# Mixture-of-experts weight stream: two written-out blocks, paired loads, and a tail summed in banks

**Profiler page.** How to read it: one execution, slowest core, us unless ns; L and a number is a source line. 1 busy time by engine, 2 the same in 40 slices (tenths; PEclk the granted TensorE clock), 3 DMA queues, 4 the chain that set the end, 5 groups by cost and what they waited for, 6 DMA issues and landing times.

```text
span 1251.8 us, 15204 instructions
## 1 busy us (share of the span) xinstructions
PE 1211.6 (97%) x6150; PEld 591.3 (47%) x6150; DVE 426.7 (34%) x777; ACT 290.4 (23%) x475; POOL 20.4 (2%) x27
## 2 busy tenths in 40 slices
PE   9999999999899999999999999999999999999996
PEld 8989998988533333333333333333333333332332
DVE  6656657655322222222222222222222222222223
ACT  6796464554311000010100001100100000000002
POOL 1011002000000000000000000000000000000000
PEclk9999999999999999999999999999999999999999
DMA  9453445875799999999999999999999999999995
GB/s 337 169 175 130 142 185 210 279 284 203 282 429 427 397 421 427 428 428 428 428 429 428 429 429 429 427 429 428 428 429 430 428 427 429 428 428 427 430 426 221
DMA packets 56312, 455.98 MB, mean 364 GB/s; under 512 B 5072, under 2 KB 9552, under 8 KB 31696
## 3 DMA queue, kind: packets, MB, share of 16 engines
q1 hardware_dynamic: 56272, 455.41, 88.3%
HBM read 453.30 MB, written 1.05 MB: 363 GB/s over the span
## 4 chain that ended last, share of the span: by engine, by line
PE 73%; DMA 22%; DVE 2%; ACT 1%; SPq 1%; issue 0%; DVEq 0%
PE bank L906 26%; DMA ring<-in_w_gate_up 20%; PE bank L932 13%; PE bank L502 6%; PE bank L504 6%; PE bank L503 6%; PE bank L867 4%; PE bank L850 3%; PE bank L860 1%; PE bank L879 1%; PE bank L896 1%; DMA ring<-in_w_down 1%; DMA ring<-in_w_in 1%; PE bank L922 1%; DVE ring_split L1314 1%; PE bank L763 0%
## 5 line engine op out<-in xcount | busy, mean ns | idle before, releaser
L906 PE MATMUL bank<-ring,scr 128*64 128x512 f32 x2016 | 449.6, 596 | 19.5 <-DMA ring<-in_w_gate_up 17.9
L906 PEld LDWEIGHTS bank<-ring,scr 128*64 128x64 f32 x2016 | 137.8, 137 | 312.1 <-issue 260.2
L932 PE MATMUL bank<-ring,scr 128*64 128x512 f32 x992 | 226.5, 598 | 2.1 <-DMA ring<-in_w_down 2.1
L1685 DVE TENSOR_TENSOR xs<-bank,xs 128x512 f32<-128x512 f32 x128 | 82.3, 686 | 357.7 <-PE bank L867 357.7
L1217 ACT ACTIVATE scr<-scr 128x512 f32<-128x512 f32 x32 | 20.2, 630 | 558.3 <-DVE scr L1708 558.3
L932 PEld LDWEIGHTS bank<-ring,scr 128*64 128x64 f32 x992 | 65.7, 136 | 121.3 <-issue 113.6
L1314 DVE TENSOR_TENSOR ring_split<-ring,ring_split 128x1024 fp32r<-128x1024 f32 x88 | 106.3, 1221 | 48.2 <-ACT ring_split L986 47.3
L986 ACT ACTIVATE ring_split<-ring 128x1024 fp32r<-128x1024 f32 x88 | 92.2, 1059 | 69.0 <-PE bank L504 61.6
L1708 DVE TENSOR_SCALAR scr<-bank 128x512 f32<-128x512 f32 x32 | 22.1, 692 | 220.2 <-PE bank L906 220.2
L502 PE MATMUL bank<-hT_split,ring_split 128*128 128x256 f32 x320 | 91.2, 285 | 1.1 <-ACT ring L1000 0.8
L503 PE MATMUL bank<-xn_split,ring_split 128*128 128x256 f32 x320 | 90.3, 282 | 0.0
(11 more groups left out here) (248 smaller groups left out, 1022.4 us busy)
## 6 DMA issues: line engine op xcount, KB each, us to landing
ring<-in_w_gate_up SPq DMA_DIRECT2D x126, 2048.0 KB, 28.2
ring<-in_w_down SPq DMA_DIRECT2D x62, 2048.0 KB, 30.3
ring<-in_w_in SPq DMA_DIRECT2D x9, 2048.0 KB, 8.2
ring<-in_w_mem_kv SPq DMA_DIRECT2D x4, 2048.0 KB, 8.3
ring<-in_w_out SPq DMA_DIRECT2D x2, 2048.0 KB, 7.8
ring<-in_w_mem_q SPq DMA_DIRECT2D x2, 2048.0 KB, 8.2
ring<-in_w_mem_o SPq DMA_DIRECT2D x2, 2048.0 KB, 8.0
ring<-in_w_in SPq DMA_DIRECT2D x4, 512.0 KB, 7.2
```

Of the source, the lines that this page charges most:

```text
L906: ins = pe.matmul(bank[k // 2][SLOTS * (k % 2):SLOTS * (k % 2) + SLOTS, :], xe[:, (j + 1) % 2, 2 * (q % 2) + r, q // 2, :], w[:, r, HALF * ...
L932: ins = pe.matmul(bank[2][SLOTS * h:SLOTS * h + SLOTS, :], actT[:, P * r + SLOTS * q:P * r + SLOTS * q + SLOTS], w[:, r, HALF * h:HALF * h ...
L1685: ins = dve.tensor_tensor(part, bank[b + h][:, :], part, ALU.add)
```

**Timings so far.**

| what | us |
|---|---|
| device time, median of 3 | 1255.32 |
| the profiled execution: device time / span | 1253.57 / 1251.8 |
| TensorE busy in the span | 1211.6 (97%) |
| TensorE waiting for gate and up units, for down units (from 330 us on) | 17.9, 2.1 |
| 455.41 MB of the queue of loads, share of 16 engines' span | 88.3% |
| TensorE work of one steady step, sum of its pieces in the chain of waits | 27.8 |
| distance of two steps in the chain of waits | 58.7 |

**Computes.**

```python
def run_block(args):
    tok, g, e = args
    xb = xf[tok]
    hgu = xb @ w_gu[e] + b_gu[e]              # w_gu[e]: 1024 x 2048
    glu, lin = jnp.split(hgu, 2, axis=-1)
    glu = jnp.minimum(glu, SWIGLU_LIMIT)
    lin = jnp.clip(lin, -SWIGLU_LIMIT, SWIGLU_LIMIT)
    act = glu * jax.nn.sigmoid(SWIGLU_ALPHA * glu) * (lin + 1.0)
    y = act @ w_down[e] + b_down[e]           # w_down[e]: 1024 x 1024
    return y.astype(jnp.float32) * g[:, None]
...
x = x + moe_ffn(rms_norm(x, norm_ffn[l]), ...)
return rms_norm(x, norm_final)
```

**Patch.** Blocks 0 and 1 are both written out with ten places. From block 2 on, two units are loaded by one transfer into two neighbouring places; a gate and up pair has rows of 32 KB per partition (four weight rows together), a down pair two runs of 16 KB. The last two steps' units are loaded singly, the very last in four parts with a semaphore each. In the last two steps the residual (`xs` times the identity) and the spreads of the last two experts are accumulated in four banks, and the norm reads the banks.

```diff
-MOE_SLOT = [5, 6, 7, 1, 4, 2, 0, 3]
+MOE_SLOT = [6, 7, 4, 5, 0, 1, 2, 3]
+OPEN_BLOCKS = 2
...
+            def gate_up_rows(e, q):
+                rows = w_gate_up[0, e, HALF * (q // 2):HALF * (q // 2) + HALF, :]
+                return rows.rearrange("(p g j) n -> p g (j n)", g=2, j=2)[:, q % 2, :]
...
+            def load_wide(b, m, e, h):
+                sp.wait_ge(expert_used, 24 * b + m - 6)
+                to, arrived = pair_of(b, m)
+                sp.dma_start(to.rearrange("p g n -> p (g n)"), w_gate_up[0, e, HALF * h:HALF * h + HALF, :]
                              .rearrange("(p j) n -> p (j n)", j=4)).then_inc(arrived, 16)
...
+            def load_downs(b, m, e):
+                sp.wait_ge(expert_used, 24 * b + m - 6)
+                to, arrived = pair_of(b, m)
+                sp.dma_start(to, w_down[0, e, :, :].rearrange("(q p j) n -> p q (j n)", q=2, j=4)
+                             ).then_inc(arrived, 16)
...
-            with sp.Fori(1, middle + 1) as b:
-                steps(b, False, False)
...
+            with sp.Fori(OPEN_BLOCKS, middle + 1) as b:
+                steps(b, 0, STEPS)
...
+            steps(b, 0, STEPS - 2)
+            for m in range(16, 24):
+                sp.wait_ge(expert_used, 24 * b + m - 7)
+                if m < 20:
+                    to, arrived = tail_unit(m)
+                    sp.dma_start(to, gate_up_rows((STEPS * b + 3) % E, m - 16)).then_inc(arrived, 16)
...
+            for r in range(4):
+                sp.dma_start(to[:, D * r:D * r + D], rows[:, r, :]).then_inc(last_in[r], 16)
...
+            def last_steps(b, j, i):
+                turn_act(i)
+                turn_comb(i)
+                pe.wait_ge(y_ready, i)
+                pe.wait_ge(added, 2 * i - 2)
+                spread(i - 1, 0, (j - 1) % 2)
...
+                    if q == 1:
+                        pe.wait_ge(added, 2 * i - 1)
+                        spread(i - 1, 1, (j - 1) % 2)
+                        residual(0, 0)
+                    if q == 2:
+                        pe.wait_ge(comb_ready, i + 2)
+                        residual(0, 1)
+                pe.wait_ge(added, 2 * i)
+                residual(1, 0)
...
+                down_half(b, 6 * j + 8, bank[2], actT, 0)
+                turn_act(i + 1)
+                residual(1, 1)
+                down_half(b, 6 * j + 9, bank[2], actT, 1)
...
+                sum_spread(0, comb[:, j % 2, :], yb, False)
+                pe.wait_ge(actT_ready, i + 2)
+                down_half(b, 6 * j + 10, bank[0], last_actT, 0)
+                down_half(b, 6 * j + 11, bank[0], last_actT, 1, last_in)
+                sum_spread(1, comb[:, j % 2, :], yb, False)
...
+                for a in range(TT):
+                    sum_spread(a, last_comb, xg, True)
...
-            for a in range(TT):
-                dve.wait_ge(spread_full, 2 * n - 1 + a)
-                add_spread(a, (0, 6)[a])
...
-                dve.scalar_tensor_tensor(xn[:, a, :], xs[:, a, :], rinv, gfin, ALU.mult,
-                                         ALU.mult).then_inc(xn_ready, 1)
+                for h in range(2):
+                    at = slice(HALF * h, HALF * h + HALF)
+                    dve.scalar_tensor_tensor(xn[:, a, at], bank[4 + 2 * a + h][:, :], rinv, gfin[:, at],
+                                             ALU.mult, ALU.mult).then_inc(out_ready, 1)
```

More of the change, by code:

```diff
@@ L101, in head @@
     rows += [diff_subln.reshape(1, P).T,
-             norm_ffn.reshape(2, 2, P, 2).transpose(2, 1, 3, 0).reshape(P, KC)]
+             norm_ffn.reshape(2, P, 4).transpose(1, 2, 0).reshape(P, KC)]
     return np.ascontiguousarray(np.concatenate(rows, axis=1))
@@ L238, in layer @@
         bias_raw = scr[:, 3584:5120]
+        last_actT = glu
+        squares = scr[:, 2048:3072]
+        last_comb = scr[:, 0:T]
         same = scr[:, 2048:2304].rearrange("p (a k e) -> p a k e", a=TT, k=TOP_K)
@@ L273, in layer @@
         expert_in = [sem(f"expert_in{k}") for k in range(RING)]
+        tail_in = [sem(f"tail_in{m}") for m in range(16, 23)]
         extra_in, spare_in, final_gain_in = sem("extra_in"), sem("spare_in"), sem("final_gain_in")
@@ L276, in layer @@
         out_done = sem("out_done")
+        last_in = [sem(f"last_in{r}") for r in range(4)]
+        sum_full, half_squared, part_mean, out_ready = (
+            sem("sum_full"), sem("half_squared"), sem("part_mean"), sem("out_ready"))
         dve_step, act_step, filler_ready = sem("dve_step"), sem("act_step"), sem("filler_ready")
@@ L323, in expert_unit, with tail_unit @@
             if isinstance(b, int):
[L324 to L329, removed]
+                g = 6 * STEPS * b + m
+                if g % 10 >= 8:
+                    return ((extra, extra_in), (spare[:, :], spare_in))[g % 10 - 8] + (16 * (g // 10 + 1),)
+                slot = MOE_SLOT[g % 10]
+                return ring[:, slot, :], expert_in[slot], 16 * (g // 10 + 1)
+            slot = MOE_SLOT[(m - 2) % 8]
+            first = MOE_SLOT.index(slot - slot % 2)
+            earlier = len(range(first, 6 * STEPS * OPEN_BLOCKS + 4, 10)) - 3 * OPEN_BLOCKS
+            return ring[:, slot, :], expert_in[slot - slot % 2], 48 * b + 16 * ((m - 4) // 8 + 1 + earlier)
+        def tail_unit(m):
+            return ring[:, MOE_SLOT[(m - 2) % 8], :], tail_in[m - 16]
         def await_full(eng, n, b, g=0):
@@ L371, in by_columns, with down_rows, pair_of @@
                 return w.rearrange("(k p) n -> p k n", p=P)[:, :, c0:c0 + HALF]
+            def gate_up_rows(e, q):
+                rows = w_gate_up[0, e, HALF * (q // 2):HALF * (q // 2) + HALF, :]
+                return rows.rearrange("(p g j) n -> p g (j n)", g=2, j=2)[:, q % 2, :]
+            def down_rows(e, q):
+                return w_down[0, e, HALF * q:HALF * q + HALF, :].rearrange("(p j) n -> p (j n)", j=4)
             def load_gate_up(b, m, e, q):
                 to, arrived, _ = expert_unit(b, m)
-                sp.dma_start(to, w_gate_up[0, e, 256 * q:256 * q + 256, :]
-                             .rearrange("(p j) n -> p (j n)", j=2)).then_inc(arrived, 16)
+                sp.dma_start(to, gate_up_rows(e, q)).then_inc(arrived, 16)
             def load_down(b, m, e, q):
                 to, arrived, _ = expert_unit(b, m)
-                sp.dma_start(to, w_down[0, e, HALF * q:HALF * q + HALF, :]
-                             .rearrange("(p j) n -> p (j n)", j=4)).then_inc(arrived, 16)
[L383 to L391, removed]
+                sp.dma_start(to, down_rows(e, q)).then_inc(arrived, 16)
+            def pair_of(b, m):
+                _, arrived, _ = expert_unit(b, m)
+                slot = MOE_SLOT[(m - 2) % 8]
+                return ring[:, slot:slot + 2, :], arrived
+            def load_wide(b, m, e, h):
+                sp.wait_ge(expert_used, 24 * b + m - 6)
+                to, arrived = pair_of(b, m)
+                sp.dma_start(to.rearrange("p g n -> p (g n)"), w_gate_up[0, e, HALF * h:HALF * h + HALF, :]
+                             .rearrange("(p j) n -> p (j n)", j=4)).then_inc(arrived, 16)
+            def load_downs(b, m, e):
[3 more added lines that the diff above has]
+                             ).then_inc(arrived, 16)
             for n in range(UNITS):
@@ L443, in _ @@
                 if 18 <= n < 21:
-                    load_gate_up(0, n - 18, 0, n - 18)
-            sp.wait_ge(quarter_used, 4 * (U_MV + 2))
-            load_gate_up(0, 3, 0, 3)
-            def steps(b, first, last):
[L451 to L466, removed]
@@ L468, in _ @@
-            steps(0, True, False)
+                    m = (0, 1, 3)[n - 18]
+                    load_gate_up(0, m, 0, m)
+            for used, m in ((20, 5), (20, 2), (21, 6), (22, 4), (22, 7)):
+                if m == 2:
+                    sp.wait_ge(mo_read, MEM_HEADS)
+                    sp.dma_start(brow, b_router.partition_broadcast(P)
+                                 .rearrange("p a d -> p (a d)")).then_inc(late_in, 16)
+                sp.wait_ge(quarter_used, 4 * used)
+                load_gate_up(0, m, m // 4, m % 4)
@@ new lines, in open_steps @@
+            def open_steps(b):
+                for j in range(STEPS):
+                    for q in range(6):
+                        g = 24 * b + 6 * j + 4 + q
+                        if g < 8 or g == 9:
+                            continue
+                        if g == 8:
+                            sp.wait_ge(logit_full, 1)
+                        else:
+                            sp.wait_ge(expert_used, g - 9)
+                        if q < 4:
+                            load_gate_up(b, 6 * j + 4 + q, STEPS * b + j + 1, q)
+                        else:
+                            load_down(b, 6 * j + 4 + q, STEPS * b + j, q - 4)
@@ L469, in _ @@
+            def steps(b, first, last):
+                for j in range(first, last):
+                    for h in range(2):
```

(188 more changed lines are left out.)

**Predicted.** From 350 us on the transfers were taken to set the pace, with DMA full at about 428 GB/s. Pause -2.0, rate -3.0 and tail +3.5 gave -1.5 us, 1253.8 us, range 1247 to 1259 us.

**Effect.** New time over old: 0.9968, so close to no change.

The changed kernel took 1251.87 us (median of 11 runs, 1249.78 to 1253.43) beside 1255.21 us for the kernel before (11 runs). The ratio is 0.9968 with a 95% interval of 0.996 to 0.9976: 3.3 us faster. A second set of six runs gave 0.9968 again (0.9956 to 0.9981). The profiled execution took 1250.19 us with a span of 1248.5 us, 3.3 us less than the span before.

What follows compares the result with a forecast made beforehand.

Steps and rivals of the forecast that it cites:

- The pause: Loads at 420 to 440 us, where ten buffers shrink to eight: 2.7 us lost, of which 2.0 us come back.
- the margin kept for the pairs' need of two free places: At the switch to pairs, which need two free places at once: only 2.0 of the 2.7 us counted as regained.
- The rate: Gate and up loads: 32 KB rows save 9 in 1,225 ns, 0.77% of some 450 us, estimated as 3.0 us.
- TensorE behind the loads at the end: Last steps: waiting for whole pairs and four added residual products put TensorE about 4.5 us behind.
- The quartered last load: Last down unit, loaded in four parts: useless with TensorE behind; about 2.7 us more saved if TensorE keeps up.
- The closing: After the last product: sums in banks shorten the 8.6 us there by only about 1 us.
- The net loss of the tail: End of the kernel: TensorE's lag less the shorter closing, a loss of 3.5 us.
- The way to the other side: Longer rows bring nothing, the switch to pairs stalls, the tail's loss remains: 1258.5 us; slower by over 0.2% had 0.28.

**Why the prediction was right in direction and too small.**

The main cause of the measured 3.3 us is that the stream of expert weights ends 5.4 us earlier (1231.0 us instead of 1236.45 us). The stream sets the pace from about 350 us on, though TensorE waits for no load before 800 us, since it first uses up the full ring. The change takes out a pause of 2.6 us and raises its rate, worth 3.0 us. Part of that, 2.1 us net, is given back in the tail. The prediction had 1253.8 us, 1.5 us faster; 1251.87 us was measured, within its range, and faster by over 0.2% was the case it held likeliest (0.42).

- **The pause, forecast 2.0 us back.** Before, the loads had a pause when ten places shrank to eight after one block. Written out for two blocks, TensorE has worked off the surplus by the time of the switch. That fits an estimate from the stream's pace: two units are 9.8 us of loads, and four steps with 1.6 us of slack (29.4 us of loads less 27.8 us of TensorE) recover 6.4 us of it, which leaves 3.4 us short (2.6 us were measured), eight steps 12.8 us. With this alone the loads ran through at 426 GB/s, the stretch from the 25th to the 80th MB was 2.6 us shorter, and the kernel took 0.9986 of the time. Right; the margin kept for the pairs' need of two free places was not needed, as the changed kernel gained the same 2.6 us.
- **The rate, forecast 3.0 us from rows of 32 KB.** The estimate took a line through two mean packet sizes and got a fixed part of 9 ns per packet. In the trace 32 KB packets took 1,216 ns (median) and 16 KB packets 613 ns, which makes 10 ns. The stretch from the 80th to the 400th MB shrank from 748.9 to 745.9 us. With pairs kept but rows of 16 KB it was 749.2 us and the kernel ran at 0.9998 of the time before, so it is the row length and not the number of transfers. The Trainium skill, in "DMA: Bandwidth & Descriptors" (Why small descriptors are slow), tells of a fixed cost per packet inside the engine; no run here shows whether the 10 ns are that cost. The Trainium skill, in "DMA: Bandwidth & Descriptors" (Where 436 GB/s comes from), puts the ceiling of the ports into SBUF at 435.2 GB/s; the means of 428 and 432 GB/s over 200 us lie below it, while single stretches of 4 us read up to 451 GB/s, above it.
- **TensorE behind the loads at the end, forecast about 4.5 us.** Measured: it ends the last down product 8.2 us after the last load instead of 3.7 us, 4.5 us more. The size came out, but not by the steps given. The prediction held that the slack of a step does not win back what waiting for whole pairs costs. It does: with pairs and the tail of before TensorE had caught up (3.7 us). The added products alone did not put it behind either: with single loads and the new tail it was 4.1 us behind. Only together do the two exceed the slack. The terms named (up to 4.9 us late, 1.6 us of slack, four products of about 1 us) add up to some 7.3 us and not to 4.5 us, so the size is in part luck. The quartered last load indeed brought nothing: TensorE began on that unit several microseconds after its last part was in.
- **The closing, forecast about 1 us shorter.** This is the term that was mis-sized. Measured: from the end of the last down product to the end of the span 9.3 us instead of 11.65 us, 2.4 us shorter. The prediction saw products and norm but did not add up the steps that disappear. Before, the second spread waited for VectorE to read the banks, VectorE added half by half, and only then were the squares taken from `xs`. Now the four last spreads run in one go (1.97 us), ScalarE squares the banks themselves, and the first half of the output leaves while the rest is scaled. Up to the end of the last scaling this makes 1.8 us (6.8 us for the 8.6 us that the prediction counted); the last store, which it left out, is 0.6 us shorter.
- **The net loss of the tail, forecast 3.5 us,** was 2.1 us, by the closing. This (1.4 us) and the pause (0.6 us) would make 2.0 us more than forecast; 1.8 us were measured. The rest lies in the stream: 0.2 us gained ahead of the 25th MB, 0.4 us lost behind the 400th. What cost the 0.4 us is open; the four parts with rows of 4 KB account for some of it at most, since with pairs and the last unit in one load 0.1 and 0.3 us were lost there too.
- **The way to the other side, 1258.5 us,** was given as the tail's loss plus a little more, but the loss alone makes 1255.3 + 3.5 = 1258.8 us. Nothing depended on it: neither of its conditions, no gain from longer rows and a stall at the switch to pairs, was met.

What the prediction did not see is that the new tail is worth something only with single loads. With two blocks written out and single loads it made the kernel faster, 1249.87 us for 1252.81 us. With pairs it is a loss: with the tail of before put back the kernel took 1249.5 us where the changed one took 1251.56 us on the same chip, since 2.3 us are won in the closing and 4.8 us spent on TensorE ahead of it, where TensorE was the engine that was late.

**What to carry to other kernels.**

A stream at its limit gains from longer rows even at 16 KB, but only the fixed part, here 10 ns of 1,226. A larger unit of arrival puts the engine that consumes it behind by up to half a unit (here 4.9 us, an estimate from 2 MB at 428 GB/s), which must be won back before the end or is paid there. Before work is moved to an engine to shorten the closing, see which engine is late at that point: the same products cost 0.4 us with single loads and 4.5 us with pairs. Two changes that each use the same slack should be measured apart and together. When a surplus of places ends, count how many steps the slack needs to work it off, and switch after that.

**What was not expected of the hardware.**

The two profiled executions of the changed kernel differ by 2.9 us for a reason that lies ahead of the changed part. The stretch from 330 to 334 us is shown below, where TensorE gathers and turns the tokens of the first expert, and a later one (columns: start and end, length, busy time of TensorE's products and weight loads, VectorE, ScalarE, GpSimd, then granted clock, DMA share, GB/s). First comes the first profile, then the second.

```profile
330.00:334.00 4.00, 2.93 (x16) 1.23 (x14) 2.96 (x14) 1.88 (x2) 0.00 (x0) 1.00 1.04 446
...
338.00:342.00 4.00, 4.00 (x20) 1.29 (x18) 0.00 (x0) 0.00 (x0) 0.00 (x0) 1.00 0.79 336
```

```profile
330.00:334.00 4.00, 3.31 (x11) 1.52 (x8) 1.55 (x8) 1.85 (x2) 0.00 (x0) 0.50 1.01 434
...
338.00:342.00 4.00, 4.00 (x22) 1.28 (x20) 0.00 (x0) 0.00 (x0) 0.00 (x0) 1.00 0.46 131
```

The granted clock was 1.00 (2.4 GHz) in one and 0.50 (1.2 GHz) in the other, after the same short idle times of 0.8 and 0.9 us around the router's products. In the second the first places come free later, the full ring makes the loads pause longer (131 GB/s from 338 to 342 us, 336 in the first), and the 25th MB lands at 350.9 us instead of 348.2 us. The spans, 1251.4 and 1248.5 us, keep that distance to the end: from the 25th to the 400th MB both took 874.6 us. In the eight profiled executions of all kernels the stretch read 1.00 three times, with the 25th MB in at 348.2 to 349.2 us, and 0.50 to 0.77 five times, with 349.7 to 350.9 us. The Trainium skill, in "TensorE: Matmul & The Clock Gate" (Part 1), describes the half rate as what TensorE falls back to when it has been too little busy; the two rows show both levels. Why one execution kept the full clock and another did not is left open here.
